# Attention's first bias, the first gates' order, and the recurrence's keys transposed by DMA

**Trace summary.** One profiled execution on the slowest core, in us unless ns is written; L12 is line 12 of the kernel. 1 busy time (PEld: TensorE's weight loads), 2 busy tenths in 40 slices (PEclk: granted clock), 3 DMA queues, 4 the chain that ended last, 5 costly groups with the idle time before them and its releaser, 6 DMA issues.

```text
span 2028.5 us, 30002 instructions; the slowest of 8 cores (2021.5 to 2028.5 us)
## 1 busy us (share of the span) xinstructions
PE 1994.4 (98%) x11728; PEld 1019.3 (50%) x11728; DVE 825.3 (41%) x1019; ACT 488.2 (24%) x760; POOL 120.2 (6%) x228
## 2 busy tenths in 40 slices
PE   6999999999999999999999999999999999999997
PEld 4885455466566444444444444444444444444443
DVE  4526555644343322221124444444444444444427
ACT  4512567634444411111101300000000000000013
POOL 2000133310000000000000000000000000000000
PEclk9999999999999999999999999999999999999999
DMA  8854333422421383434464814444444433334424
GB/s 231 225 100 89 71 63 63 84 61 59 95 61 34 67 205 71 86 62 94 83 145 84 154 38 78 83 84 83 83 84 83 68 67 69 68 67 78 84 42 166
DMA packets 43563, 183.36 MB, mean 90 GB/s; under 512 B 28321, under 2 KB 28321, under 8 KB 29857
## 3 DMA queue, kind: packets, MB, share of 16 engines
q0 software_dynamic: 11664, 144.71, 38.3%
q1 hardware_dynamic: 31762, 36.73, 6.0%
HBM read 303.06 MB, written 8.39 MB: 154 GB/s over the span
## 4 chain that ended last, share of the span: by engine, by line
PE 97%; DMA 1%; DVE 1%; ACT 1%; issue 0%; POOL 0%; ACTq 0%; DVEq 0%; POOLq 0%; SPq 0%
PE ps L342 53%; PE ps L955 19%; PE ps L633 8%; PE ps L568 5%; PE ps L787 4%; PE ps L979 2%; PE ps L830 1%; PE ps L808 1%; DMA xt_c<-xw 1%; PE ps L985 0%; PE ps L689 0%; PE ps L553 0%; DVE xn_a L1270 0%; ACT junk L1001 0%; DMA ybT<-ybt_d 0%
## 5 line engine op out<-in xcount | busy, mean ns | idle before, releaser
L1461 DVE TENSOR_TENSOR hres<-hres,ps 128x2048 f32<-128x2048 f32 x119 | 272.2, 2287 | 243.8 <-PE ps L955 225.4
L342 PE MATMUL ps<-uT_own,wslot_a 128*128 128x512 bf16 x1536 | 347.8, 381 | 1.4 <-DVE uT_own L1497 1.4
L342 PEld LDWEIGHTS ps<-uT_own,wslot_a 128*128 128x128 bf16 x1536 | 150.0, 98 | 181.4 <-issue 5.1
L342 PE MATMUL ps<-uT_own,wslot_d 128*128 128x512 bf16 x1024 | 230.3, 379 | 0.0
L955 PE MATMUL ps<-wslot_c,hid_a 128*128 128x512 bf16 x896 | 202.5, 379 | 0.0
L955 PE MATMUL ps<-wslot_b,hid_b 128*128 128x512 bf16 x896 | 202.5, 379 | 0.0
L342 PEld LDWEIGHTS ps<-uT_own,wslot_d 128*128 128x128 bf16 x1024 | 100.2, 98 | 120.8
L955 PEld LDWEIGHTS ps<-wslot_b,hid_b 128*128 128x128 bf16 x896 | 87.6, 98 | 105.8
L955 PEld LDWEIGHTS ps<-wslot_c,hid_a 128*128 128x128 bf16 x896 | 87.6, 98 | 105.8
L1207 ACT ACTIVATE rr_a<-ps 128x512 f32<-128x512 f32 x64 | 38.2, 597 | 378.6 <-PE ps L342 378.6
L342 PE MATMUL ps<-uT_own,wslot_b 128*128 128x512 bf16 x576 | 128.7, 379 | 0.0
(11 more groups left out here) (329 smaller groups left out, 2274.9 us busy)
## 6 DMA issues: line engine op xcount, KB each, us to landing
wslot_a<-w_up POOLq DMA_DIRECT2D x8, 2048.0 KB, 23.8
wslot_c<-w_down POOLq DMA_DIRECT2D x8, 2048.0 KB, 16.5
wslot_d<-w_up POOLq DMA_DIRECT2D x8, 2048.0 KB, 23.7
wslot_b<-w_down POOLq DMA_DIRECT2D x8, 2048.0 KB, 16.8
wslot_a<-w_gate POOLq DMA_DIRECT2D x6, 1536.0 KB, 11.2
hres<-xw SPq DMA_DIRECT2D x8, 1024.0 KB, 22.6
wslot_b<-w_gate POOLq DMA_DIRECT2D x5, 1536.0 KB, 11.0
wslot_c<-w_gate POOLq DMA_DIRECT2D x5, 1536.0 KB, 10.8
```

The lines of the kernel that those rows point to most:

```text
L342: ins = e.matmul(out, lhsT=lhs[i], rhs=rhs[i], start=i == 0, stop=i == len(lhs) - 1)
L1461: e.tensor_tensor(out=hres[:, t, :], in0=hres[:, t, :], in1=y, op=ALU.add).then_inc(y_d, 1)
```

**Starting point.**

| what | value |
|---|---|
| median of 3 runs (lowest, highest) | 2027.15 us (2027.01, 2027.6) |
| the profiled execution, its own time / its span | 2030.09 us / 2028.5 us |
| busy: TensorE matmul, VectorE, ScalarE, GpSimd | 98%, 41%, 24%, 6% |
| granted TensorE clock, 344.4 to 356.3 us (recurrence) | 1.00 |
| granted TensorE clock, 431.5 to 440 us (attention's start) | 0.60 |
| DMA transposes of 128x256 in attention, issue to landing | median 2.3 us, longest 11.7 us |
| DMA transposes of 128x2048 (`xn` to `uT_own`), issue to landing | 4.2 us shortest, median 6.1 us |
| weight loads in the recurrence, issue to landing | 1.5 MB: 11.8 to 12.1 us; 2 MB: 14.8 to 16.0 us |

**Task.**

```python
D_MODEL = 2048; BATCH = 4; SEQ = 2048; CHUNK = 64
HG_HEADS = 8; HG_DK = HG_DV = 128; AT_HEADS = 16; AT_DH = 64; LEFT_CHUNKS = 8; D_FF = 4 * D_MODEL

def step(S, inp):                                   # HGRN2, one chunk of 64 tokens
    qc, kc, vc, gc = inp
    b = jnp.cumsum(gc, axis=2)
    ...
    S_new = jnp.exp(b_last[:, :, 0, :])[..., None] * S + jnp.einsum(
        'bhsk,bhsv->bhkv', kc * jnp.exp(b_last - b), vc)
    return S_new, o_inter + o_intra

def chunk_band_attention(q, k, v, rel_bias):
    ...
    s = jnp.einsum('bhnqd,bhnkd->bhnqk', qc, kb).astype(jnp.float32) * (Dh ** -0.5) + bias[:, None]
    p = jax.nn.softmax(s, axis=-1).astype(v.dtype)
    o = jnp.einsum('bhnqk,bhnkd->bhnqd', p, vb)
    ...

def mixer_block(u, w_in, lb, hg_norm_w, rel_bias, w_branch_a, w_branch_b, w_out):
    z = u @ w_in
    hq, hf, hi, hg, aq, ak, av, gates = jnp.split(z, SPLIT_POINTS, axis=-1)
    f = jax.nn.sigmoid(hf.astype(jnp.float32))
    g = lb + (1.0 - lb) * f
    kk = 1.0 - g
    ...
    gate_a, gate_b = jnp.split(jax.nn.sigmoid(gates), 2, axis=-1)
    merged = gate_a * (y_a @ w_branch_a) + gate_b * (y_b @ w_branch_b)
    return merged @ w_out

h = x + mixer_block(rms_norm(x, norm_mix_w), ...)
h = h + jnp.square(jax.nn.relu(rms_norm(h, norm_mlp_w) @ w_up)) @ w_down
return rms_norm(h, norm_final_w)
```

**Change tried.** The bias of attention's first head pair and the first score sum are made by VectorE before its last product of the recurrence (`dve_om(e, 15)`), no longer after it. After attention, the gates' branch matmuls go in the order (0,2), (0,3), (2,2), (1,3), (2,3), where it was (0,2), (0,3), (1,3), (2,2), (2,3). From block 2 of the recurrence on, SyncE's queue transposes `b_kT` into `b_tok` by DMA; TensorE's four transposes and ScalarE's copy are left out in these 14 blocks, and the waits follow.

```diff
-        return {(1, 2): 7, (0, 2): 8, (0, 3): 9, (1, 3): 10, (2, 2): 11, (2, 3): 12}[i, part]
+        return {(1, 2): 7, (0, 2): 8, (0, 3): 9, (2, 2): 10, (1, 3): 11, (2, 3): 12}[i, part]
...
             bias(0)
+
+            for n in range(2, 16):
+                e.wait_ge(d_kT, n + 1)
+                e.wait_ge(p_u, n - 1)
+                e.dma_start_transpose(out=b_tok[n % 2], in_=b_kT[n % 2]).then_inc(k_t[n % 2], 16)
             e.wait_ge(p_o, 16)
...
             if n:
-                e.wait_ge(a_tok, n)
+                if n < 3:
+                    e.wait_ge(a_tok, n)
                 e.wait_ge(d_As, n)
...
-            for j in range(4):
-                ins = e.transpose(out=bt[:, j * 128:(j + 1) * 128], in_=kT[:, j * 128:(j + 1) * 128], identity=ident_b)
-            ins.then_inc(p_tr, 1)
+            if n < 2:
+                for j in range(4):
+                    ins = e.transpose(out=bt[:, j * 128:(j + 1) * 128], in_=kT[:, j * 128:(j + 1) * 128], identity=ident_b)
+                ins.then_inc(p_tr, 1)
...
         def pe_u(e, n):
 
-            e.wait_ge(a_tok, n + 1)
+            if n < 2:
+                e.wait_ge(a_tok, n + 1)
+            else:
+                e.wait_ge(k_t[n % 2], 16 * (n // 2))
...
-            for i in range(32):
-                for part in range(3 if i == 1 else 2 if i < 3 else 0, 4):
-                    if i < 2 and part == 3:
-
-                        for k in range(4):
-                            e.wait_ge(y_t[k], 112 if i == 0 and k > 1 else 128)
-                    pe_gate(e, i, part)
+            for i, part in [(0, 2), (0, 3), (2, 2), (1, 3), (2, 3)] + [(i, part) for i in range(3, 32) for part in range(4)]:
+                if i < 2 and part == 3:
+
+                    for k in range(4):
+                        e.wait_ge(y_t[k], 112 if i == 0 and k > 1 else 128)
+                pe_gate(e, i, part)
...
-                act_tok(e, n)
+                if n < 2:
+                    act_tok(e, n)
...
                 e.wait_ge(p_A, n - 1)
-                e.wait_ge(p_tr, n - 1)
+                if n < 4:
+                    e.wait_ge(p_tr, n - 1)
+                else:
+                    e.wait_ge(k_t[n % 2], 16 * (n // 2 - 1))
...
             dve_at_drain(e, 5)
+
+            dve_bias(e, 0)
+            e.wait_ge(td_b, 2)
+            dve_scores(e, 0)
             dve_om(e, 15)
...
         def dve_attn(e):
-            dve_bias(e, 0)
             for P in range(64):
                 j, qt = P // 8, P % 8
-                if qt == 0:
-                    e.wait_ge(td_b, 2 * (j + 1))
-                dve_scores(e, P)
+                if P:
+                    if qt == 0:
+                        e.wait_ge(td_b, 2 * (j + 1))
+                    dve_scores(e, P)
```

More of the change, by code:

```diff
@@ L287, in build_nc @@
         hd_g, hd_P, hd_k, hd_s, hd_one = sem("hd_g"), sem("hd_P"), sem("hd_k"), sem("hd_s"), sem("hd_one")
+        k_t = [sem("k_t_%s" % c) for c in "ab"]
         n_t = [sem("n_t_%s" % c) for c in "ab"]
@@ L431, in wait_unit_used @@
             elif u < U_OUT:
-                e.wait_ge(g_p, 8 * (u - U_GT + 1) if u > U_GT else 10)
+                e.wait_ge(g_p, 8 * (u - U_GT + 1) if u > U_GT else 11)
             elif u < U_MLP:
@@ L1087, in act_tok @@
             e.wait_ge(p_tr, n + 1)
-            if n >= 2:
-                e.wait_ge(p_u, n - 1)
             e.activation(out=b_tok[n % 2], in_=bk[3].bitcast(BF16)[:, 0:512].rearrange("p (a b) -> p a b", b=128),
```

**Outcome.** The edit hardly moved the run time (-0.27%).

The kernel after takes 2022.88 us (median of 13 runs) against 2028.04 us for the kernel before, timed beside it (13 runs); the ratio is 0.9973, 95% interval 0.9965 to 0.9982. That is, by the ratio, 5.5 us less (3.7 to 7.1), where 9.2 us were forecast.

The account below looks back on a forecast made before the run. TensorE, busy for 98% of the span, was taken to set the time. Savings of 2.5 + 2.7 + 1.5 + 3.1 less 0.6 lost made 9.2 us, thus 2018 us, range 2013 to 2028.

Parts of the forecast that it names:

- The entry's gaps: Entry to attention: TensorE's waits of 1.62 and 1.30 us would shrink to about 0.4 us, giving 2.5 us.
- The clock behind the gaps: Entry to attention: 16 matmuls behind the waits would take some 3.62 us instead of 6.30, 2.7 us if the clock holds.
- The gates: Gates after attention: eight matmuls of the third gate would fill the 1.51 us wait for the last transpose, about 1.5 us.
- Four transposes a block on TensorE: Recurrence: taking these off TensorE would save about 3.1 us over fourteen blocks.
- Odd blocks' transposes, just ahead of the weight load: Recurrence: weight load issued 2.8 us after the key is ready, just late enough for a transpose estimated at 2.6 us.
- The strongest way to a slower kernel: Odd blocks' transposes caught by the weight load, up to 8 us late, seven times, clock falling: near 2065 us; slower 0.15.
- Even blocks' transposes: Recurrence: they land at the weight load's end, early for 12 us loads, about level for two of 15 to 16: 0.6 us lost.

**Why the prediction was right in direction and too large in size.**

The main cause of the measured gain is the entry to attention. Moving the first bias and the first score sum ahead of VectorE's last product of the recurrence took, alone, 4.3 us off the kernel (2.2 to 6.3), of 5.5 us for the whole change (3.7 to 7.1). With the gates' order on top it was 5.3 us. The DMA transposes of the keys gave on top of entry and gates nothing that can be measured on the slowest core: without them the kernel was 5.3 us faster than before, with them 5.5.

**The time, 2018 us in a range of 2013 to 2028.** Measured were 2022.88. The largest part of what is missing from the 9.2 us is the recurrence's: a net 2.5 us was forecast for it (3.1 less 0.6 lost), and 0.2 were measured (5.5 less 5.3, which the intervals cannot tell from nothing). In the mean over the cores of the profiled execution the recurrence did become 1.66 us shorter, but on the four cores that end last only 0.4 to 1.1; with the transposes of blocks 12 and 14 alone back on TensorE the whole gain was 8.1 us. The entry was forecast at 5.2 us and measured 4.3, the gates at 1.5 and measured some 1.0, with intervals of some 2 us either way. These two terms were read on core 4 of the profiled execution, the slowest core (2028.5 us span) of an execution that took 2030.09 us, and then taken off the median of 2027.15. On that core both were the largest of the eight. Between that core of before and the slowest of after lie 8.4 us; between the means of the stages over eight cores 5.4 us.

**The entry's gaps, 2.5 us.** Right. TensorE had waited 1.62 and 1.30 us there. On the two cores where the clock did not fall (1 and 7) the stretch from the last recurrence block to attention's fourth scores went from 27.32 to 25.06 us: 2.26 us. What is left of the gap was estimated at 0.4 us and is 0.72 to 0.76, GpSimd's fill behind its last product.

**The clock behind the gaps, 2.7 us.** The mechanism was right, the size was that of one core. After the same two gaps the next 16 matmuls took 6.30 us on core 4 before, at a granted clock of 0.60 (431.5 to 440 us), but 3.62 us on core 7, at 1.00 (428 to 433.6 us), whose timeline reads:

```profile
428.01 0.46 PE L808 MATMUL ps<-aqT_a,akT_a 64*128 64x128 bf16 x10 [1.62 <-DVE tmpS_a L1400]
429.76 0.46 PE L830 MATMUL ps<-Vext_a,PT_a 128*128 128x65 bf16 x10 [1.30 <-ACT Vext_a L1147]
430.06 3.62 PE L342 MATMUL ps<-uT_own,wslot_a 128*128 128x512 bf16 x16
```

By core the loss was 0 to 2.90 us, 1.36 in the mean (entry before, less 27.32). With one gap of 0.72 to 0.76 us in place of the two it was nil on all eight cores of each of the four kernels that have the new entry; where the transposes were changed alone and the gaps left, four of eight cores lost 1.4 to 3.0 us again. The Trainium skill ("TensorE: Matmul & The Clock Gate", Part 1: The HAM clock gate) says that the clock has a full and a half rate, and that how many matmuls run slow at a kernel's start differs from run to run. The 0 to 2.90 us, in the middle of a kernel, agree.

**The gates, 1.5 us.** The forecast was that other matmuls fill TensorE's wait for attention's last DMA transpose. They do, but the size was that of one core: on the profiled core the group waited 1.51 us, on the other seven 0 to 0.4. The last transpose landed in 4.0 us there and in 2.8 us on core 0. Between before and after the stretch shrank by 0.53 us in the mean (1.58 on core 4, 0.2 to 0.5 on the others). Of two kernels with the new entry and no DMA transposes the one with the new gates' order was 0.85 us better in the mean over cores and executions. Nor is the gain the order's alone: with the keys' transposes changed alone and the old order, attention's last transpose landed in 2.3 us on every core and TensorE did not wait. Why it lands sooner there is open.

**Four transposes a block on TensorE, 3.1 us.** Right: a block went from 11.91 to 11.69 us, and on the core without a wait (1) blocks 1 to 15 took 3.03 us less.

**Odd blocks' transposes, just ahead of the weight load.** Right: on core 4 they were issued 2.7 us ahead of the load and most landed in 2.4 us (estimated 2.6). The strongest way to a slower kernel, that these be caught by the load, did not come about: 7 of the 56 on eight cores were late (3.9 to 5.5 us, five of them in block 13, behind block 12's wait), and all still landed ahead of their use.

**Even blocks' transposes, 0.6 us lost under the two 2 MB loads.** That they land at the load's end was right; the 0.6 us was the term most under-sized, on the cores that set the end. Between issue and need lie 7.1 us (366.79 to 373.9 on core 4). Where block 12's load took 14.2 to 14.7 us (four cores) the transpose landed in 6.9 to 7.7 us and TensorE waited 0 to 0.7 us; where it took 15.9 to 16.4 us it landed in 8.0 to 8.7 us, and with block 14 these four cores waited 1.9 to 2.6 us in all. Seen from the load's issue the need comes 15.4 us later (358.54 to 373.9). The forecast set the 15 to 16 us loads read on core 4 against that and let the transpose land with them, while on the latest cores the load took up to 16.4 us and the transpose ended another half microsecond behind it. The loads of the kernel before spread more than the forecast's figures show: its 11.8 to 12.1 us for 1.5 MB are medians by slot on core 4, while the single loads took 10.4 to 13.8 us over all cores, and 2 MB took 13.0 to 17.3, the longest in block 14 on core 1:

```profile
wslot_b<-w_at POOLq DMA_DIRECT2D x1, 2048.0 KB, 17.3
```

That this loss is real and comes of these two blocks is shown by the run in which blocks 12 and 14 alone went back to TensorE: their waits are gone on all eight cores, and the kernel takes 2020.27 us, 8.1 us less than before. In that form the transposes of the twelve other blocks are worth some 2.8 us (8.1 less the 5.3 without any of them), though the even ones among them fly under 1.5 MB loads.

**What stays open.** Behind the gates the kernel after takes 0.43 us longer in the mean than before, most on the cores that come there first. TensorE's waits there are the same; the time lies behind its last matmul (11.22 us to the end of the span in the mean, 10.79 before). It is there in the run with the transposes alone too (11.16) and not where blocks 12 and 14, or all blocks, are on TensorE (10.69 to 10.74). So it goes with the late keys; by what way was not shown.

**What to carry to other kernels.**

Before a gap is priced by the profile of the slowest core, look at the same gap on the other cores: what is common to all comes off the median, and what one core had in one execution (the clock's share, a late landing) came off it here only in part. A transpose on TensorE that costs 0.22 us is worth moving to a DMA where it lands ahead of its use; under a bulk load, count it as landing just behind the load's end on the core where that is latest, and choose block by block. Here twelve blocks gained 2.8 us and two lost nearly as much. And a gap of TensorE can cost more than its length when its clock falls behind it, so a stage's first small operation belongs ahead of the previous stage's last.

**What the runs showed of the hardware that was not expected.**

In these traces a small DMA transpose that is issued into a running weight load lands just behind the load's end. On core 4 the transposes of blocks 4, 6, 8 and 10 took 5.6 to 6.2 us under 1.5 MB loads of 13.1 to 13.8 us, block 12's took 8.7 us under 2 MB and 16.4 us; with no load beside it, it is 2.4 us. On core 4 each of these landings is 0.5 to 0.7 us behind that of the load; on core 1, whose 1.5 MB loads took 10.8 to 11.5 us, so that the transposes went out only 2.5 to 3.3 us ahead of their end, 0.8 to 1.2 us behind. The packets make this plausible: the 14 transposes added 7616 packets, so 544 each, 34 on each of 16 engines if they are spread evenly, while the weight queue moved 144.71 MB in 11664 packets, 12.4 KB each, which makes about 169 packets of a 2 MB load, 11 on each engine. The Trainium skill ("DMA: Bandwidth & Descriptors", Queues, rings and completion order) says that an engine takes packets from its queues in turn; an estimate by that page: if 34 small packets alternate with at most 11 large ones, the load runs out first, and the transpose ends behind it. The landings agree; the order of packets on an engine was not read.

How long a weight load takes goes with which of two neighbouring cores is behind. In all six traces, in each of the four pairs of cores (0 and 1, 2 and 3, 4 and 5, 6 and 7), the core that came to block 1 later had the longer load in block 12: 14.8 to 16.9 us against 13.0 to 15.2, by 1.2 us or more in each of the 24 pairs. In the kernel after the four cores that waited longest for the keys are these later ones, so the wait puts a core that is behind further behind. Why the later core's load is the longer one was not tested.

The clock's fall behind the same two gaps at attention's start differed by core and execution (0, some 1.4 to 1.7, or 2.8 to 3.0 us), with nothing in TensorE's rows ahead of it that tells the cores apart. With the transposes changed alone it fell as well behind single waits of 1.98 and 2.23 us (granted clock 0.62 and 0.57 in the stretch behind them), but not behind 2.04 and 2.09 us on two other cores.
